# First projection of a one-core encoder layer: a tile's query, key and gate-sum transposes placed inside the next tile, gate logits placed behind the queries, constants built inside the block, and the queries' weights loaded first

**Profiler page.** One profiled execution on the slowest core, in us unless ns is written; L12 is line 12 of the kernel. 1 busy time (PEld: TensorE's weight loads), 2 busy tenths in 40 slices (PEclk: granted clock), 3 DMA queues, 4 the chain that ended last, 5 costly groups with the idle time before them and its releaser, 6 DMA issues. The chain is left out here.

```text
span 3924.0 us, 78271 instructions
## 1 busy us (share of the span) xinstructions
PE 3663.6 (93%) x30263; PEld 2196.5 (56%) x30264; DVE 1619.3 (41%) x3477; ACT 966.5 (25%) x1735; POOL 236.0 (6%) x346
## 2 busy tenths in 40 slices
PE   7999997999999999979999989956999999999988
PEld 4444446888888888855555655434333333333333
DVE  1222223767676767667777533352111111111117
ACT  2222221333333333315555411110000000000003
POOL 0000001000000000001011000000000000000005
PEclk9999998999999999979999999977999999999999
DMA  5122212000000000011211332205657666744328
GB/s 221 54 72 72 72 58 60 10 10 18 10 18 10 18 10 18 10 28 61 57 55 55 132 126 89 86 23 209 275 198 298 241 257 258 280 178 171 151 106 310
DMA packets 145510, 430.21 MB, mean 110 GB/s; under 512 B 30696, under 2 KB 73840, under 8 KB 132976
## 3 DMA queue, kind: packets, MB, share of 16 engines
q1 hardware_dynamic: 126736, 359.27, 24.6%
q0 software_dynamic: 11616, 42.21, 3.0%
q10 hardware_dynamic: 6912, 25.17, 1.7%
HBM read 750.99 MB, written 78.27 MB: 211 GB/s over the span
## 5 line engine op out<-in xcount | busy, mean ns | idle before, releaser
L2763 PE MATMUL e_H<-e_w,e_xT 128*64 128x512 f32 x1536 | 685.7, 600 | 17.1 <-DMA e_w<-in_moe_w 13.8
L2764 PE MATMUL e_H<-e_w,e_xT 128*64 x1536 | 685.5, 600 | 0.0
L296 PE MATMUL fp<-f_w,f_xT 128*128 128x512 f32 (+1 forms) x1360 | 533.1, 547 | 10.1 <-DMA f_w<-in_w_in 9.7
L715 PE MATMUL rp_pa<-r_xT,w_rwkv 128*128 128x128 f32 x3808 | 483.4, 281 | 11.3 <-DMA r_xT<-scratch_xT 11.3
L715 PEld LDWEIGHTS rp_pa<-r_xT,w_rwkv 128*128 128x128 f32 x3808 | 449.4, 193 | 46.3 <-issue 35.1
L2763 PEld LDWEIGHTS e_H<-e_w,e_xT 128*64 128x64 f32 x1536 | 207.9, 138 | 432.3 <-issue 405.6
L296 PEld LDWEIGHTS fp<-f_w,f_xT 128*128 128x128 f32 x1360 | 244.7, 200 | 262.4 <-issue 260.7
L2782 PE MATMUL e_Y<-e_w,e_gT 128*64 128x512 f32 x768 | 339.8, 595 | 1.0 <-DMA e_w<-in_moe_w 1.0
L2783 PE MATMUL e_Y<-e_w,e_gT 128*64 x768 | 339.8, 595 | 0.0
L2782 PEld LDWEIGHTS e_Y<-e_w,e_gT 128*64 128x64 f32 x768 | 101.3, 137 | 197.2 <-issue 189.6
L2764 PEld LDWEIGHTS e_H<-e_w,e_xT 128*64 128x64 f32 x1536 | 207.9, 138 | 0.2
(11 more groups left out here) (410 smaller groups left out, 5234.4 us busy)
## 6 DMA issues: line engine op xcount, KB each, us to landing
e_w<-in_moe_w SPq DMA_DIRECT2D x288, 2048.0 KB
scratch_ypad<-e_y ACTq DMA_DIRECT2D x48, 512.0 KB, 2.7
scratch_xT<-f_xT SPq DMA_DIRECT2D x17, 512.0 KB
r_xT<-scratch_xT SPq DMA_DIRECT2D x17, 512.0 KB, 3.6
scratch_h<-m_h SPq DMA_DIRECT2D x17, 512.0 KB, 2.6
z_h<-scratch_h SPq DMA_DIRECT2D x17, 512.0 KB
f_x<-in_x_prompt SPq DMA_DIRECT2D x16, 512.0 KB, 3.7
c_v<-in_cache_fox_v SPq DMA_DIRECT2D x4, 2048.0 KB, 12.9
```

The source lines that it names most:

```text
L296: mm = eng.matmul(out, xT[:, slot, k, :], w[:, k, a:a + n], start=(k == 0), stop=(k == KD - 1))
L715: mm = eng.matmul(pre_bank(bank)[:, f * P:(f + 1) * P], w[:, d, (i + f) * P:(i + f + 1) * P], xT[:, slot, d, :], start=(d == 0), stop=(d = ...
L2763: eng.matmul(out[lower, :], xT[:, s, k, lower], w[:, SECOND, k, :], start=on, stop=off)
L2764: mm = eng.matmul(out[upper, :], xT[:, s, k, upper], w[:, bass.ds(place, 1), k, :], start=on, stop=off)
```

**Timings so far.**

| | before |
|---|---|
| time, median of 3 runs | 3921.42 us (3918.68 to 3926.62) |
| time of the profiled execution | 3925.78 us |
| its span | 3924.0 us |
| TensorE (PE) busy | 3663.6 us, 93% |
| VectorE (DVE) busy | 1619.3 us, 41% |
| ScalarE (ACT) busy | 966.5 us, 25% |
| PE idle ahead of the projection's products (L296) | 10.1 us, 9.7 of them for the weights |
| granted TensorE clock, mean | 0.958 of full speed |

**Reference program.**

```python
p = x @ lp['w_in']                  # here the columns from RWKV_COLS = 1792 on
q, k, v, fl, og = jnp.split(pf, [D_F, 2 * D_F, 3 * D_F, 3 * D_F + FOX_HEADS], axis=-1)
logf = jax.nn.log_sigmoid((fl + b_f).astype(jnp.float32))
return rms_norm(hd(q), q_g), rms_norm(hd(k), k_g), hd(v), logf, og
...
c = jnp.swapaxes(jnp.cumsum(logf, axis=1), 1, 2)   # of all frames so far; later stages read it
```

**Patch.**

- `constants` no longer opens a block of its own; the projection's GpSimd program calls the same instructions.
- The loads are issued in the order frames of tile 0, weights of queries, of keys, frames of tile 1, weights of values, small rows, weights of gates, weights of the RWKV stage.
- TensorE's order in tile t is: queries, gate logits, keys, transposes of tile t-1's queries and sums, transposes of tile t+1's frames, values, transposes of tile t-1's keys, gate sums, gates. In tile 0 the gate logits stand right ahead of the gate sums. The last tile's own transposes stand behind the loop.
- The copies on ScalarE and VectorE follow that order. The transposed frames are stored as soon as they are made, on a semaphore of their own; the other seven stores of a tile are issued within the next one.
- The loop over tiles is unrolled.

```diff
-    with nc.Block() as block:
-        @block.gpsimd
-        def _(pool):
...
+    def make(pool):
+        n = [0]
...
+    keep["make_constants"] = make
...
-        W_PARTS = {"fg": (3 * DG, FCOLS), "q": (0, DG), "k": (DG, 2 * DG), "v": (2 * DG, 3 * DG)}
+        W_PARTS = {"q": (0, DG), "k": (DG, 2 * DG), "v": (2 * DG, 3 * DG), "fg": (3 * DG, FCOLS)}
-        pe = Steps(sem("f_pe_steps"), ["f", "q", "k", "cum", "v", "g", "qT", "cT", "kT"])
-        act = Steps(sem("f_act_steps"), ["e", "l", "q", "k", "rms", "v", "g", "qT"])
+        pe = Steps(sem("f_pe_steps"), ["q", "k", "v", "g"])
+        gate_pe = Steps(sem("f_gate_pe_steps"), ["f", "cum"])
+        turned_pe = Steps(sem("f_turned_pe_steps"), ["qT", "cT", "kT"])
+        act = Steps(sem("f_act_steps"), ["q", "e", "l", "k", "rms", "v", "g"])
+        turned_act = Steps(sem("f_turned_act_steps"), ["qT"])
-        STORES = 8
+        STORES = 7
...
+            frames(0)
+            weights("q")
+            weights("k")
+            frames(1)
+            weights("v")
+            weights("fg")
+            sp.dma_start(keep["w_rwkv"][:, :, :], w_rows[:, :, 0:RCOLS]).then_inc(keep["w_rwkv_loaded"], 16)
...
+            for t in range(TILES):
+                sp.wait_ge(*xpe.after("xT1", t))
+                if t + 2 < TILES:
+                    frames(t + 2)
+                sp.wait_ge(*xact.after("xT1", t))
+                sp.dma_start(io["xT"][t, :, :], xT[:, t % 2, :, :].rearrange("p k t -> p (k t)"))\
+                  .then_inc(turned_stored[t % 2], 16)
+                if t:
+                    stores(t - 1)
+            stores(NT)
...
         @block.gpsimd
         def _(pool):
-
+            keep["make_constants"](pool)
...
+            def product(t, a, out):
+                for k in range(KD):
+                    mm = eng.matmul(out, xT[:, t % 2, k, :], w[:, k, a:a + out.shape[1]], start=(k == 0), stop=(k == KD - 1))
+                return mm
+
+            def part(t, name, a, out):
+                eng.wait_ge(w_loaded["fg" if name == "g" else name], 16)
+                eng.wait_ge(*act.after(name, t - 1))
+                product(t, a, out).then_inc(*pe.done(name))
+
+            def gate_logits(t):
+                eng.wait_ge(w_loaded["fg"], 16)
+                eng.wait_ge(*dve.after("carry", t - 1))
+                product(t, 3 * DG, S[:, 0:HEADS]).then_inc(*gate_pe.done("f"))
+
+            def gate_sums(t):
+                eng.wait_ge(*dve.after("logf", t))
+                eng.wait_ge(*turned_dve.after("cT", t - 1))
+                eng.matmul(S[:, 8:16], keep["upto"][:, :], lf[:, t % 2, :], start=True, stop=True)
+                eng.matmul(S[:, 16:24], keep["ones"][:, :], lf[:, t % 2, :], start=True, stop=True)\
+                   .then_inc(*gate_pe.done("cum"))
+
+            def turn_queries(t):
                 eng.wait_ge(*dve.after("q2", t))
+                eng.wait_ge(*turned_dve.after("kT", t - 1))
                 for a in range(PAIRS):
                     mm = eng.transpose(T[:, a * P:(a + 1) * P], qn[:, a * P:(a + 1) * P], keep["ident"][:, :])
+                mm.then_inc(*turned_pe.done("qT"))
+
+            def turn_sums(t):
+                eng.wait_ge(*dve.after("carry", t))
+                if t < NT:
+                    eng.wait_ge(*dve.after("fb", t + 1))
+                eng.transpose(S[0:HEADS, 128:128 + P], negc[:, :], keep["ident"][:, :]).then_inc(*turned_pe.done("cT"))
+
+            def turn_keys(t):
                 eng.wait_ge(*dve.after("k2", t))
+                eng.wait_ge(*turned_act.after("qT", t))
                 for a in range(PAIRS):
+                    mm = eng.transpose(T[:, a * P:(a + 1) * P], kn[:, t % 2, a * P:(a + 1) * P], keep["ident"][:, :])
+                mm.then_inc(*turned_pe.done("kT"))
+
+            def tile(t):
+                eng.wait_ge(*xact.after("xT1", t))
+                part(t, "q", 0, Q[:, :])
+                if t:
+                    gate_logits(t)
+                part(t, "k", DG, K[:, :])
+                if t:
+                    turn_queries(t - 1)
+                    turn_sums(t - 1)
+                if t < NT:
+                    turn_x(t + 1)
+                part(t, "v", 2 * DG, V[:, :])
+                if t:
+                    turn_keys(t - 1)
+                else:
+                    gate_logits(t)
+                gate_sums(t)
+                part(t, "g", 3 * DG + HEADS, G[:, :])
+
+            turn_x(0)
+            for t in range(TILES):
+                tile(t)
+            turn_queries(NT)
+            turn_sums(NT)
+            turn_keys(NT)
...
+            def copy_queries(t):
+                eng.wait_ge(*turned_pe.after("qT", t))
+                eng.wait_ge(stored[t % 2], 16 * STORES * (t // 2 + 1))
+                eng.copy(qT[:, t % 2, :], T[:, :]).then_inc(*turned_act.done("qT"))
+
+            def tile(t):
+                slot = t % 2
                 for n, (name, bank) in enumerate((("q", Q), ("k", K))):
                     eng.wait_ge(*pe.after(name, t))
                     eng.wait_ge(*dve.after(f"{name}1", t - 1))
                     eng.copy(qk[:, n, :], bank[:, :]).then_inc(*act.done(name))
+                    if name == "q":
+                        eng.wait_ge(*dve.after("negabs", t))
+                        eng.activation(fb[:, 2, :], fb[:, 1, :], ACT.Exp).then_inc(*act.done("e"))
+                        eng.wait_ge(*act.after("e", t))
+                        eng.activation(fb[:, 3, :], fb[:, 2, :], ACT.Ln, bias=1.0).then_inc(*act.done("l"))
+                if t:
+                    copy_queries(t - 1)
+                if t < NT:
+                    copy_x(t + 1)
                 eng.wait_ge(*dve.after("mean", t))
                 eng.activation(ss[:, 1, :], ss[:, 0, :], ACT.Sqrt).then_inc(*act.done("rms"))
 
+                eng.wait_ge(stored[slot], 16 * STORES * (t // 2 + 1))
                 eng.wait_ge(*pe.after("v", t))
                 eng.copy(vn[:, slot, :], V[:, :]).then_inc(*act.done("v"))
                 eng.wait_ge(*pe.after("g", t))
                 eng.activation(og[:, slot, :], G[:, :], ACT.Sigmoid).then_inc(*act.done("g"))
+
+            copy_x(0)
+            for t in range(TILES):
+                tile(t)
+            copy_queries(NT)
```

More of the change, by code:

```diff
@@ L121, in constants @@
     ]
-    n = [0]
-    with nc.Block() as block:
-        @block.gpsimd
-        def _(pool):
[L126 to L147, removed]
@@ L148, in constants, with step @@
-    keep["constants"] = n[0]
+    keep["constants"] = sum(1 if s[2] is None else 2 for s in shapes) + 7
+    def make(pool):
+        n = [0]
+        def step(ins):
+            n[0] += 1
+            ins.then_inc(ready, 1)
+            return n[0]
+        for out, back, op, col, row, base, fill in shapes:
+            count = step(pool.memset(out[:, :], back))
+            if op is not None:
+                pool.wait_ge(ready, count)
+                step(pool.affine_select(out=out[:, :], in_=out[:, :], compare_op=op, fill=fill, base=base,
+                                        pattern=[[col, P]], channel_multiplier=row))
+        step(pool.iota(ids[:, 0, :], pattern=[[1, EXPERTS]], base=0, channel_multiplier=0))
+        count = step(pool.iota(ids[:, 1, :], pattern=[[1, GROUPS], [0, PER_GROUP]], base=0, channel_multiplier=0))
+        pool.wait_ge(ready, count)
+        step(pool.tensor_copy(keep["expert_id"][:, :], ids[:, 0, :]))
+        step(pool.tensor_copy(keep["group_of"][:, :], ids[:, 1, :]))
+        count = step(pool.memset(halves[:, :], 0.0))
+        pool.wait_ge(ready, count)
+        step(pool.memset(halves[0:DH, 0:DH], 1.0))
+        step(pool.memset(halves[DH:P, DH:P], 1.0))
+        pool.wait_ge(ready, n[0])
+        assert n[0] == keep["constants"]
@@ L188, in fox_projection @@
         stored = [sem(f"f_stored{s}") for s in (0, 1)]
+        turned_stored = [sem(f"f_turned_stored{s}") for s in (0, 1)]
         pool_ready = sem("f_pool_ready")
@@ L206, in _, with frames, weights @@
             begin_stores(sp, stored, 16 * STORES)
-            for slot in (0, 1):
-                sp.dma_start(x[:, slot, :], io["x_prompt"][0, slot * P:(slot + 1) * P, :]).then_inc(x_loaded[slot], 16)
+            begin_stores(sp, turned_stored)
+            def frames(t):
+                if t < NT:
+                    sp.dma_start(x[:, t % 2, :], io["x_prompt"][0, t * P:(t + 1) * P, :]).then_inc(x_loaded[t % 2], 16)
+                else:
+                    sp.wait_ge(pool_ready, 1)
+                    sp.dma_start(x[0:NEW, 0, :], io["x_sample"][0]).then_inc(x_loaded[0], 16)
+            def weights(name):
+                a, b = W_PARTS[name]
+                sp.dma_start(w[:, :, a:b], w_rows[:, :, RCOLS + a:RCOLS + b]).then_inc(w_loaded[name], 16)
+            frames(0)
[3 more added lines that the diff above has]
+            weights("v")
             with nc.allow_non_contiguous_dma(reason="small rows for all partitions"):
@@ L212, in _, with stores @@
```

(152 more changed lines are left out.)

4 lines of the change are left out of this document (2 added, 2 removed).

**Outcome.** The kernel now needs 1.0% less time.

The changed kernel takes 3881.97 us (median of 4 runs, 3879.71 to 3882.25), the kernel before 3921.97 us in the same comparison: a ratio of 0.9895, 95% interval 0.988 to 0.9909. That is 40 us less, about twice the 19 us forecast, and outside the range of 3895 to 3911.

The account below looks back on a forecast made before the run. TensorE was taken to bound the kernel in the projection. Steady tiles 10, start 8.8 and tail 0.4 summed to about 19 us off 3921.4, so 3902 us was predicted, range 3895 to 3911.

Parts of the forecast that it names:

- No product is removed: Projection's steady tiles: all products stay, so only 16 of 17 waits of the keys' transposes vanish, 10 us.
- The price of 15.78: Tile's group of products including the gate logits, used to price the logits' own time: 15.78 - 2 x 7.11 = 1.6 us.
- The waits of the steady tiles: Keys' transposes waiting for ScalarE's copy of the queries: 16 of 17 waits vanish, 16 x 0.62 = 10 us.
- The start: Projection's beginning: queries' product starts earlier, less logits' time and log-sigmoid wait, 12.9 - 1.6 - 2.5 = 8.8 us gained.
- the 12.9 assumed: Start: queries' weights land near 11.5 us, so the queries' product starts there and not at 24.40, 12.9 us earlier.
- the logits' own time: Start: gate logits, which before ran in a gap between two landings, now cost 1.6 us.
- the 2.5 us wait for the log-sigmoid: Tile 0: gate sums come right behind the logits, so TensorE waits 2.5 us for the log-sigmoid chain.
- The tail: Projection's end: keeps its shape but is one store shorter, some 0.4 us gained.
- The rival named as strongest: Gate sums wait in every tile, 16 x 2.5 = 40 us, giving 3942; slower by over 0.2% had chance 0.03.

**Why the prediction was wrong.**

The direction was right and the size was not: 19 us were forecast and 40 came. The kernel went from 3921.97 to 3881.97 us, where 3902 was forecast.

**The main cause is the clock, which the sum left out.** In the kernel before, the granted TensorE clock fell from 2.4 to 1.2 GHz for a moment in most tiles of the projection, each time at the tile's end, where the transposes of queries and sums, a 0.62 us stall, the keys' transposes and the 8-column product of the gate logits follow one another. Each fall cost 1.7 us (tiles of 34.1 us against 32.4), and the profiled execution had 13 of them, 22.1 us. With the logits' product moved from behind the transposes to behind the queries' product (and the weights loaded in that order), the falls went, the 16 tile intervals took 519.8 us and not 541.8, and the kernel took 3894.75 us where the unchanged one beside it took 3919.68. So 22 us of the gain are the falls. The step of the prediction that failed took every product at the same price before and after ("No product is removed", so only waits could go). The sign was in the kernel before, whose clock over the projection was 0.96 and whose group of 48 matmul records took 15.78 us in one tile and 17.38 in others, as here:

```profile
565.38 17.38 PE L296 MATMUL fp<-f_w,f_xT 128*128 128x8 f32 x48
...
45.00:598.90 553.90, 542.84 (x1647) 272.32 (x1645) 125.21 (x279) 156.33 (x228) 0.96 (x1) 0.96 0.21 72
```

The price of 15.78 was taken from a quick tile, and the slow ones were not asked about. The Trainium skill, TensorE: Matmul & The Clock Gate, in the section Terms, prices such time at the throttled time multiplied by one less the clock's share; at half clock that is half of it. By this trace, 1.7 us lost in a stretch of 8 us with a mean clock of 0.79: 8 x 0.21 = 1.7, so the trace agrees.

**What makes it fall is open; it is not idle time alone.** Putting the stall back into the changed kernel left the clock at full speed in the steady tiles and cost 14.5 us. A stall of 2.09 us in every tile, with the logits elsewhere, was followed by two falls and not 13, so the logits beside the transposes are not needed for a fall, and a stall more than three times as long brought fewer of them. Gathering the light work again, logits and frames' transposes among it, with only 0.35 us of waiting, brought back seven falls and 3911.59 us. And the original order without the stall (keys transposed into another bank) had none, at 3887.48 us: there the stall of 0.62 us was needed as well.

One thing changed in these runs together with the content: the time between two 512-column products in which TensorE waits or does light work. By the trace records it is, where no fall lengthens it, 3.4 to 3.7 us at a tile's end of the kernel before (13 falls), 3.95 us in the kernel with the light work gathered (seven), 3.1 to 3.4 us with the stall of 2.09 us (two), 2.7 us with the keys in another bank, 2.6 us with the stall put back, 1.7 to 2.0 us with the logits moved, and 1.5 us or less in the changed kernel (none in these four). The one fall of the changed kernel stands where this time is longest, 4.9 us in tile 0 with the wait of 2.5 us and the fall itself. No run kept the length and changed the content, so which of the two counts is not shown; that the gathered kernel has the longer time and fewer falls than the kernel before says that length is not all.

The same page of the Trainium skill, under A second HAM failure mode: psum-queue depth-cycling, tells of short idle times between groups of products that make the clock go up and down. The original order, where the falls went with its 0.62 us stall, agrees; the stall put back into the changed kernel, 0.71 us in each tile without a fall, does not, and for this kernel these measurements decide.

**The waits of the steady tiles** (forecast 10 us, as 16 x 0.62) were worth more than their rows show. The kernel before with only the bank of the keys changed, set against the kernel before with only the logits moved, both without a fall, took 507.5 us for the 16 intervals and not 519.8: 12.3 us, some 0.77 per tile. The two also differ in the logits' place. The changed kernel with the stall put back points the same way: 0.90 us more per tile where the rows show 0.71 us more waiting. The rest, 507.5 to 504.2 us, came with the new order and the unrolled loop together; no run splits those 3.2 us.

**The start** (forecast 8.8 us) gave 7.3 us: the first tile's sigmoid came at 47.87 and not 55.14. The queries' product started 13.9 us earlier, a little better than the 12.9 assumed, the logits' own time and the 2.5 us wait for the log-sigmoid came as said, but the clock fell once around that wait (0.79 from 36 to 44 us), 1.7 us more. Of the 0.8 us that are left, 0.5 are the first 32 records of the wide products, which took 16.16 us and not 15.63. Constants inside the block, alone, gave 5.0 us at the first sigmoid and 4.3 us in time.

**The tail** (forecast 0.4 us, for one store less) gave 0.8.

The terms add to 22.0 + 12.3 + 3.2 + 7.3 + 0.8 = 45.6 us, which is how much earlier the next stage starts (564.52 against 610.15). The terms are read from one profiled execution of each kernel. At the end of their spans 43.5 us are left; the medians differ by 40.0, as the profiled execution of the kernel before was 3.8 us above its median. In between the RWKV stage was 5.5 us shorter and the expert stage 10 us longer; there TensorE waited 20.3 us for expert weights and not 13.8. Nothing in those stages was changed, and no run isolates this.

The rival named as strongest, gate sums that wait in every tile as in tile 0, did not come about: they waited in tile 0 alone.

**What to carry to other kernels.**

Before a reordering is priced, compare the same group of products in several tiles and read the granted clock stretch by stretch; where both vary with a TensorE share near 98%, a reordering can be worth more than the waits it hides. In this kernel narrow products and transposes were better spread between wide products than collected at a tile's end: moving one 8-column product behind the queries' was worth 25 us of 3920. Where the light work stays together, a short stall in it can cost more than itself: taking away 0.62 us per tile was worth 32 us, since the falls of the clock went with it. A stall on TensorE also cost a little more than its idle time in the profile, here some 0.77 us for 0.62 and 0.90 for 0.71.

**What the runs showed of the hardware.**

- The clock fell to half 13 times although TensorE was never idle for more than 0.62 us in the steady tiles, and only twice with 2.09 us of idle time in each of them. The length of the idle time alone did not decide.
- The falls are not the same in each tile: the kernel before had none between 168 and 326 us, with the same instructions in each tile. The kernel with the light work gathered again spread over 19.5 us in ten runs, the changed kernel over 2.5 us in four; but the kernel before with the keys in another bank, without a fall in the trace of one run, spread over 12.6 us in four, so whether the number of falls makes the spread is not shown.
